# Last attention stage of a decoder kernel: queries in four column groups, a hand-placed order with half splits, the sink as a column, scaling on GpSimd

## The diff under test

The queries are projected in four groups of 256 columns in place of two of 512, and turned, normed and scored group by group. The steps of heads, high splits, low splits and output halves are listed one by one, and the tiles from the sixth of the stage on are split in halves. The negated sink is written into an extra column of the probabilities and is the starting value of the row minimum, so the exponential and its sum take it in. There are four buffers of probabilities in place of three. Scaling by the reciprocal runs on GpSimd. The first token block's probabilities are turned into the free ends of the score banks, and the copied transposes lie in another buffer.

```diff
-SW_GROUPS = [(1024, 256), (0, 512), (512, 512)]
+SW_GROUPS = [(1024, 256)] + [(256 * n, 256) for n in range(4)]
...
-        sw_probs = work[:, 0:2304].rearrange("p (b k s) -> p b k s", b=3, k=2)
-        sw_probsT = work[:, 2304:3840].rearrange("p (b k s) -> p b k s", b=2, k=2)
-        sw_squares = arena[:, 0:2560]
-        sw_rope = arena[:, 2560:4096]
+        sw_probs = work[:, 0:4 * 772].rearrange("p (b k s) -> p b k s", b=4, k=2)
+        sw_probsT = mix.rearrange("p t d -> p (t d)")[:, 0:1536].rearrange("p (b k s) -> p b k s", b=2, k=2)
+        sw_squares = arena[:, 0:2304]
+        sw_rope = arena[:, 2304:3584]
...
         def slide_order():
 
-            project = project_steps("sw")
-            out = project[:4] + [("k_norm",)] + project[4:6] + [("k_scale",), ("q_norm", 0)] + project[6:7]
-            out += [("k_turn",), ("q_turn", 0)] + project[7:8] + [("q_scale", 0), ("score", 0)] + project[8:9]
-            out += [("score", 1), ("scale", 0)] + project[9:]
-            out += [("turn", 0), ("q_norm", 1), ("score", 2), ("scale", 1), ("q_turn", 1), ("value", 0), ("turn", 1),
-                    ("score", 3), ("scale", 2)]
-            for u in range(1, 7):
-                if u == 1:
-                    out.append(("q_scale", 1))
-                out += [("value", u), ("out", u - 1), ("turn", u + 1)]
+            p = project_steps("sw")
+            out = [p[0], p[1], ("heads", 0, 0), ("heads", 0, 1), ("v_out",), ("hi", 2), ("k_norm",), p[2], ("heads", 1, 0),
+                   ("lo", 2), ("k_scale",), ("hi", 3), p[3], ("k_turn",), ("heads", 1, 1), ("lo", 3), ("q_norm", 1),
+                   p[4], ("q_turn", 1), ("heads", 2, 0), ("hi", 4), p[5], ("q_scale", 1), ("score", 0), ("heads", 2, 1),
+                   ("lo", 4), p[6], ("q_turn", 2), ("scale", 0), ("score", 1), ("heads", 3, 0), ("q_norm", 2),
+                   p[7], ("scale", 1), ("q_scale", 2), ("score", 2), ("heads", 3, 1), ("hi", 5, 0), ("q_norm", 3),
+                   ("turn", 0, 1), ("lo", 5, 0),
+                   p[8], ("turn", 0, 0), ("q_turn", 3), ("heads", 4, 0), ("scale", 2), ("score", 3), ("hi", 5, 1),
+                   ("turn", 1, 1), ("lo", 5, 1),
+                   p[9], ("turn", 1, 0), ("heads", 4, 1), ("value", 0), ("hi", 6, 0), ("q_scale", 3), ("scale", 3),
+                   ("lo", 6, 0), ("score", 4), ("q_turn", 4), ("q_norm", 4)]
+            for u in range(2, 8):
+                halves_ = (6 + (u - 1) // 2, (u - 1) % 2)
+                out += [("turn", u, 1), ("out", u - 2, 0), ("turn", u, 0), ("value", u - 1), ("hi", *halves_), ("out", u - 2, 1)]
+                if u + 2 < 8:
+                    out.append(("scale", u + 2))
+                if u == 2:
+                    out.append(("q_scale", 4))
+                out.append(("lo", *halves_))
                 if u + 3 < 8:
                     out.append(("score", u + 3))
-                if u + 2 < 8:
-                    out.append(("scale", u + 2))
-            return out + [("value", 7)]
+            return out + [("value", 7), ("hi", 9, 1), ("lo", 9, 1), ("out", 6, 0), ("out", 6, 1)]
...
             def slide_scores(u):
 
                 hf = u // 4
-                w.wait_ge(heads_v, ("k", 0))
-                w.wait_ge(heads_a, ("q", hf, u % 4 // 2))
+                w.wait_ge(heads_a, "k")
+                w.wait_ge(heads_a, ("q", 1 + u // 2))
                 wait_bank(4)
                 wait_bank(5)
                 for t in range(NT):
...
                 last.then_inc(*scored.inc(("sw", u)))
                 bank_free[4] = bank_free[5] = (topped, ("sw", u))
 
-            def slide_turn(u):
-                pr = sw_probs[:, u % 3]
+            def slide_turn(u, t):
+
+                pr = sw_probs[:, u % 4]
                 w.wait_ge(scaled, u)
-                for t, b in ((1, TURNED), (0, SUM)):
+                for b in ((4, 5), (TURNED,))[t]:
                     wait_bank(b)
-                    a, nk = SEEN[t]
-                    for k in range(2):
-                        for c in range(nk // P):
-                            last = e.transpose(ps[:, b, k * nk + c * P:k * nk + (c + 1) * P], pr[:, k, a + c * P:a + (c + 1) * P], ident)
-                    last.then_inc(*probs_turned.inc(("sw", u, t)))
-                    bank_free[b] = (probs_a if t else probs_v, ("sw", u))
+                for k in range(2):
+                    if t == 0:
+                        last = e.transpose(ps[:, 4 + k, 384:512], pr[:, k, 0:P], ident)
+                    else:
+                        for c in range(NT):
+                            last = e.transpose(ps[:, TURNED, k * S + c * P:k * S + c * P + P], pr[:, k, P + 1 + c * P:2 * P + 1 + c * P],
+                                               ident)
+                last.then_inc(*probs_turned.inc(("sw", u, t)))
+                if t == 0:
+                    bank_free[4] = bank_free[5] = (probs_v, ("sw", u))
+                else:
+                    bank_free[TURNED] = (probs_a, ("sw", u))
...
-            def slide_out(c0, n_chunks):
-                for n in range(2):
+            def slide_out(chunks, halves_):
+                for n in halves_:
                     for t in range(NT):
                         b = 2 * n + t
-                        for c in range(c0, c0 + n_chunks):
+                        for c in chunks:
                             tile_, k = o_tiles["sw"][c // 2], c % 2
...
+                if half_ is not None:
+                    k = slice(plan[n][0] // 2 * half_, plan[n][0] // 2 * (half_ + 1))
+                    w.wait_ge(d_slot[n % SLOTS], n)
+                    e.activation(hi[:, k], r[:, k], ACT.Copy).then_inc(*hi_split.inc(n if half_ else (n, 0)))
+                    return
...
             def slide_exps(u):
-                pr, st = sw_probs[:, u % 3], sw_stats[:, u % 3]
-                neg, den, extra, extra_e = (st[:, 4 * n:4 * n + 4] for n in (0, 1, 3, 4))
-                w.wait_ge(sink_summed, (u, "extra"))
-                e.activation(extra_e, extra, ACT.Exp).then_inc(*sink_exped.inc(u))
+
+                pr, st = sw_probs[:, u % 4], sw_stats[:, u % 4]
+                neg, den = st[:, 0:4], st[:, 4:8]
+                w.wait_ge(topped, ("sw", u))
                 for t in range(NT):
                     a, nk = SEEN[t]
                     for k in range(2):
-                        n = 2 * t + k
-                        last = e.activation(pr[:, k, a:a + nk], pr[:, k, a:a + nk], ACT.Exp, bias=neg[:, n:n + 1], scale=-1.0,
+                        n, s = 2 * t + k, slice(a + t, a + t + nk + 1)
+                        last = e.activation(pr[:, k, s], pr[:, k, s], ACT.Exp, bias=neg[:, n:n + 1], scale=-1.0,
                                             accum_out=den[:, n:n + 1])
...
+                    elif kind == "heads":
+                        slide_squares(*step[1:])
...
+                    elif kind == "hi":
+                        split(in_tiles["sw"][0][0] + step[1], *step[2:])
+                    elif kind in ("k_turn", "q_turn"):
+                        key, c = ("k", 8) if kind == "k_turn" else (("q", step[1]), 2 * step[1] - 2)
+                        w.wait_ge(heads_turned, key)
+                        e.activation(qkT[:, c:c + 2, :], ps[:, 3, :].rearrange("p (k s) -> p k s", k=2), ACT.Copy
+                                     ).then_inc(*heads_a.inc(key))
                     elif kind == "score":
                         slide_exps(step[1])
-                    elif kind == "turn":
+                    elif kind == "turn" and step[2] == 1:
                         slide_copy(step[1])
...
+                if half_ is not None:
+                    k = slice(plan[n][0] // 2 * half_, plan[n][0] // 2 * (half_ + 1))
+                    w.wait_ge(hi_split, n if half_ else (n, 0))
+                    e.tensor_tensor(lo[:, k], r[:, k], hi[:, k].bitcast(F32), ALU.subtract
+                                    ).then_inc(*lo_split.inc(n if half_ else (n, 0)))
+                    return
...
-                n, col, gvec = (2, 1024, qk_gain[:, HD:2 * HD]) if g == 0 else (8, 512 * (g - 1), qk_gain[:, 0:HD])
+                n, col, gvec = (2, 1024, qk_gain[:, HD:2 * HD]) if g == 0 else (4, 256 * (g - 1), qk_gain[:, 0:HD])
...
             def slide_tops(u):
-                pr, st = sw_probs[:, u % 3], sw_stats[:, u % 3]
-                neg, extra = st[:, 0:4], st[:, 12:16]
+                pr, neg = sw_probs[:, u % 4], sw_stats[:, u % 4, 0:4]
+                w.wait_ge(neg_sunk, "sinks")
+                if u >= 4:
+                    w.wait_ge(probs_turned, ("sw", u - 4, 0))
+
+                e.tensor_copy(view(pr[:, 0, P:P + 1], [[386, 2], [S + 1, 2]]), view(neg_sinks[:, 2 * u:2 * u + 2], [[1, 2], [0, 2]]))
                 w.wait_ge(scored, ("sw", u))
-                w.wait_ge(neg_sunk, "sinks")
-                w.wait_ge(heads_scaled, 1 + u // 4)
-                if u >= 3:
```

(133 more changed lines are left out.)

6 lines of the change are left out of this document (3 added, 3 removed).

## What the kernel has to compute

```python
q = rms_norm_2(q, q_gain); k = rms_norm_2(k, k_gain)
q = apply_partial_rope(q, ...); k = apply_partial_rope(k, ...)
scores = einsum(q, k_band) * HEAD_DIM ** -0.5
mask = (k_pos >= 0) & (k_pos <= q_pos) & (q_pos - k_pos < 128)
scores = where(mask, scores, -inf)
m = maximum(max(scores, -1), sink)
p = exp(scores - m)
probs = p / (sum(p, -1) + exp(sink - m))
o = einsum(probs, v_band)
return o @ w_out          # x = x + this, then the last feed-forward
```

## Baseline

| | |
|---|---|
| time, median of 3 runs | 1732.74 us (1731.2 to 1734.95) |
| the profiled execution: its time, its span | 1735.03 us, 1733.2 us |
| busy share of the span | TensorE 96%, VectorE 54%, ScalarE 45%, GpSimd 4% |
| the stage: last projections begin, output product ends | about 1426 and 1536 us |
| pace of back-to-back matmuls at the full clock | 0.227 us for 128x512, 0.119 us for 128x256 |
| one 128x2048 split: ScalarE, VectorE | 1.91 us, 2.29 us |
| scaling of the probabilities on VectorE | 8.8 us in the stage (32 instructions) |
| small operations for the sink | on VectorE 0.16 us each, three a unit; on ScalarE 0.20 us, one a unit |

### Its profile

One profiled execution on the slowest core, in us unless ns is written; L12 is line 12 of the kernel. 1 busy time (PEld: TensorE's weight loads), 2 busy tenths in 40 slices (PEclk: granted clock), 3 DMA queues, 4 the chain that ended last, 5 costly groups with the idle time before them and its releaser, 6 DMA issues.

```text
span 1733.2 us, 26022 instructions
## 1 busy us (share of the span) xinstructions
PE 1666.2 (96%) x11245; PEld 1511.1 (87%) x11245; DVE 940.5 (54%) x1214; ACT 774.3 (45%) x957; POOL 77.2 (4%) x114
## 2 busy tenths in 40 slices
PE   7999999999999999899999889999999997789999
PEld 6887999989889999899998779999999985579998
DVE  4565554565655555654564536555654556555454
ACT  4444434354444343534346645343544344454432
POOL 1110000020100000100000000000000001000000
PEclk9999999999999999999999999999999998799999
DMA  8422555652236555455554325555565553135652
GB/s 283 119 98 81 194 187 187 184 189 98 85 123 194 173 192 174 144 194 186 180 173 142 122 73 180 186 190 178 169 194 186 181 173 117 49 116 177 194 173 95
DMA packets 200604, 274.35 MB, mean 158 GB/s; under 512 B 14004, under 2 KB 160522, under 8 KB 200490
## 3 DMA queue, kind: packets, MB, share of 16 engines
q1 hardware_dynamic: 200350, 272.64, 48.8%
q10 hardware_dynamic: 140, 0.04, 0.0%
HBM read 271.53 MB, written 1.13 MB: 157 GB/s over the span
## 4 chain that ended last, share of the span: by engine, by line
PE 90%; DVE 5%; ACT 3%; issue 1%; DMA 1%; ACTq 0%; SPq 0%; DVEq 0%
PE ps L592 27%; PE ps L593 26%; PE ps L594 26%; PE ps L772 2%; PE ps L793 2%; DVE w_lo L1440 2%; PE ps L782 1%; ACT w_hi L1102 1%; PE ps L945 1%; DVE hT_lo L1449 1%; ACT work L1367 1%; DVE x L1551 0%; DVE work L1957 0%; PE ps L602 0%; DMA work<-in_t_table 0%
## 5 line engine op out<-in xcount | busy, mean ns | idle before, releaser
L1440 DVE TENSOR_TENSOR w_lo<-raw,w_hi 128x2048 fp32r<-128x2048 f32 (+1 forms) x252 | 576.2, 2288 | 507.3 <-ACT w_hi L1102 506.4
L592 PE MATMUL ps<-hT_hi,w_hi 128*128 128x256 f32 x2432 | 693.9, 285 | 0.0
L593 PE MATMUL ps<-hT_lo,w_hi 128*128 128x256 f32 x2432 | 688.4, 283 | 0.0
L594 PE MATMUL ps<-hT_hi,w_lo 128*128 128x256 f32 x2432 | 688.3, 283 | 0.0
L1102 ACT ACTIVATE w_hi<-raw 128x2048 fp32r<-128x2048 f32 (+1 forms) x252 | 480.7, 1909 | 419.4 <-PE ps L594 416.1
L592 PEld LDWEIGHTS ps<-hT_hi,w_hi 128*128 128x128 f32 x2432 | 466.2, 192 | 3.5 <-issue 0.5
L593 PEld LDWEIGHTS ps<-hT_lo,w_hi 128*128 128x128 f32 x2432 | 466.2, 192 | 3.3 <-issue 0.5
L594 PEld LDWEIGHTS ps<-hT_hi,w_lo 128*128 128x128 f32 x2432 | 466.2, 192 | 0.0
L592 PE MATMUL ps<-w_hi,ffT 128*128 128x512 f32 x528 | 208.9, 396 | 0.0
L593 PE MATMUL ps<-w_lo,ffT 128*128 128x512 f32 x528 | 208.6, 395 | 0.0
L594 PE MATMUL ps<-w_hi,ffT 128*128 128x512 f32 x528 | 208.5, 395 | 0.0
(11 more groups left out here) (187 smaller groups left out, 1200.2 us busy)
## 6 DMA issues: line engine op xcount, KB each, us to landing
raw<-in_ffn_w_gate_up SPq DMA_DIRECT2D x176, 512.0 KB, 4.8
raw<-in_ffn_w_down SPq DMA_DIRECT2D x44, 1024.0 KB, 4.8
raw<-in_w_gate SPq DMA_DIRECT2D x44, 512.0 KB, 4.0
raw<-in_w_up SPq DMA_DIRECT2D x44, 512.0 KB, 5.0
raw<-in_w_down SPq DMA_DIRECT2D x22, 1024.0 KB, 4.9
raw<-in_w_in SPq DMA_DIRECT2D x18, 1024.0 KB, 5.3
raw<-in_sb_w_in SPq DMA_DIRECT2D x12, 1024.0 KB, 5.1
raw<-in_w_o SPq DMA_DIRECT2D x16, 512.0 KB, 4.2
```

Of the source, the lines that this page charges most:

```text
L592: e.matmul(o, a_hi, b_hi, start=start, stop=False)
L593: e.matmul(o, a_hi, b_lo, start=False, stop=False)
L594: return e.matmul(o, a_lo, b_hi, start=False, stop=stop)
L1440: e.tensor_tensor(lo, r, hi.bitcast(F32), ALU.subtract).then_inc(*lo_split.inc(n))
```

## Expected

Waits between engines, not TensorE's throughput, bound the last attention stage: 105 us against a floor of about 66. About half of the 39 us would go, 8 in projections and 13 behind, giving 1712 us, between 1700 and 1729.

## On the chip

Change in run time: -1.3%.

The changed kernel takes 1711.12 us in the median of 4 runs (1708.27 to 1711.65), the kernel before on the same chips 1731.97 us. The ratio is 0.9872, 95% interval 0.9857 to 0.9887: 22.2 us faster by the ratio, and inside the range.

A forecast was written before the change was run, and what follows sets the result against it.

The forecast's parts named there:

- a floor for TensorE's work: Last attention stage: projections 22.8 us, output product 21.8, eight units of 2.41, turning 2.2; about 66 us at full clock.
- about half: Last attention stage: about half of 39 us of idle time and low clock goes, 8 us in projections, 13 behind.
- this wait: Behind the projections: units wait for whole splits, 1.91 us ScalarE then 2.29 us VectorE, before the values' 0.43 us copy.
- The relief of VectorE: Each unit loses three small VectorE operations and one ScalarE exponential; scaling, 8.8 us in the stage, leaves VectorE.
- some 2 us a unit: GpSimd in the last attention stage: should keep up, at 0.38 us median for one 128x128 scaling.
- The rival: GpSimd's scalings stretch to 2.5 us, 10 us a unit; stage ends near 1541 us, kernel about 1738; slower, chance 0.08.
- The low clock: Last attention stage: granted clock of 0.84 and 0.78, counted with idle time in the 39 us above TensorE's floor.
- The loop's term: Output loop behind the query projections: roughly 13 us of idle time and low clock goes.
- eight more: Query projections: eight more rounds of small rotary operations on VectorE, off TensorE's path once scores are spread out.

## Looking back

### Why the prediction was right, and which of its terms were not

The prediction said 1712 us: of the 39 us that the stage took above a floor for TensorE's work, about half would go, 8 us in the query projections and 13 us in the output loop behind them. The kernel took 1711.12 us, ratio 0.9872 (0.9857 to 0.9887), 22.2 us less.

**The main cause is the finer order of the output loop.** Undoing its two parts, half splits and the slack between turns, copies and values, put the changed kernel back to 1725.05 us (ratio 0.9962), 15.6 of the 22.2 us won. Half splits alone, put into the kernel before with nothing else, brought 11.6 us (ratio 0.9933). What happened there is a wait: every other unit's values on TensorE waited for a copy on VectorE, which stood behind a split of 1.91 us on ScalarE and then one of 2.29 us on VectorE. The prediction named this wait, and this step held. What it did not see is that the two parts partly replace each other. Undone one by one they lost 2.6 and 5.1 us, together 15.6. Inside the stage, counted in each profiled execution from the last transpose ahead of its first projection to the start of the eighth unit's values, it is 4.6 and 6.6 us, together 15.1.

**The relief of VectorE was counted as part of the gain; it is a small part.** With the scaling moved back to VectorE, 8.7 us more of its busy time in the stage, the changed kernel took 1711.31 us, the same within the intervals. Its profiled execution had reached the stage 2.2 us earlier, though, and inside the stage it was 3.2 us slower: a middle unit took 7.04 us in place of 6.52 us. With the loop's order undone, undoing all the relief, sink column too, cost 2.6 us more by the ratio, within the overlap of the intervals, and 3.0 us inside the stage. Scaling on GpSimd put alone into the kernel before gave 1731.12 us, ratio 0.9996 (0.9984 to 1.0008): four scalings take 3.00 us there in place of 1.1 us on VectorE, and the turns waited 6.4 us for them. VectorE was not full, 29.98 us busy of 60 in the loop of the kernel before; what mattered most was what its copy stood behind. The prediction counted three small VectorE operations of 0.16 us out of each unit for the sink, and left out what comes in for them: a copy of 0.19 us into the extra column, and masking that takes 0.24 us more a unit. On VectorE the sink column gives back almost all that it saves.

**GpSimd kept up, but its price was too low.** The prediction took 0.38 us for a 128x128 scaling, from an instruction that scales the identity into another tile, and some 2 us a unit. The in-place scaling of the probabilities took on average 0.60 us for 128x128 and 1.10 us for 128x256, 3.4 us a unit. The rival, a stretch to 10 us a unit, did not come, and a unit's 6.5 us had room for 3.4. Where no split ran on VectorE beside them the four took 3.01 us, with a half split beside them 3.53 us, and 4.57 us with a whole one in the kernel whose splits were made whole again. The Trainium skill, SBUF — State Buffer, section "Who interferes with whom", states that a VectorE instruction with two SBUF inputs contends with a GpSimd instruction that reads SBUF. The trace agrees in kind: a split reads two tiles of SBUF.

**The low clock was rightly counted into what could be won.** The prediction put idle time and low clock into one sum. TensorE was busy for 71.59 us in the stage after, for 81.38 us before, with slightly more matmuls, at a granted clock of 0.92 and then 1.00 in place of 0.84 and 0.78 (1 is 2.4 GHz, one half is 1.2 GHz). That the clock is a cause and not only a sign was shown by six matmuls that add zeros, put into each unit's wait in the kernel before: clock 1.00 from 1490 to 1530 us, and 1725.86 us, 7.3 us faster (ratio 0.9958, 0.9945 to 0.9972) with all splits whole. A pair of units took 14.4 us in place of 16.9 us. With twelve the clock was full too, but a unit's 2.88 us of added matmuls stood on the path and the time was that of the kernel before, 0.9997. The two parts of the gain therefore overlap: half splits shorten the wait, and with half splits alone the clock was 1.00 from 1482 to 1536 us. The Trainium skill, TensorE: Matmul & The Clock Gate, section "HAM oscillation — how this bites in real kernels", describes bursts of matmuls with waits between them that start at the half clock each time. The trace before agrees: from 1490 us on the values of a unit take 1.55 us behind a wait of 2.8 us or more, and 0.87 us behind none or a short one (0.6 us).

**The loop's term was too small.** In the profiled executions 5.0 us were won up to the values of the second unit and 19.0 us from there to the eighth. The new order has by then done about 2.9 us more of TensorE's work (an estimate from the paces of the kernel before), so by work done it is about 8 us in the projections, as forecast, and about 16 us in the loop in place of 13. The projection stretch has a cost that the prediction miscounted: four more rounds of gains and rotary operations than before (eight in place of four), not eight more. They are smaller, and VectorE is busy with them for 9.1 us in place of 6.2 us. With the loop's order and the relief undone, the kernel was still faster than the one before, by 4.0 us (ratio 0.9977, 0.9964 to 0.9991) and by 6.5 us inside the stage. This rest holds the four groups, the placement of splits and scores between the projections, four buffers in place of three, and the place of the turned probabilities; they were not told apart.

The sum came out within 1 us of the measured time, and part of that is luck: "about half" was a judgement and not a sum of causes, the loop gave more than its term, and the relief that stood beside it gave only about 3 us.

### What to carry to other kernels

Ask what the instruction that another engine waits for stands behind in its own engine's program; cutting the long neighbour in two brought 11.6 us here, where taking 8.7 us of work off that engine brought about 3 us. Undo the parts of a change in pairs too: two ways of hiding one wait look smaller one by one than together. Compare small effects inside the stage that they touch: up to 5 us of the total time here came from ahead of it. And price a wait of TensorE by the clock that it costs behind it, which was worth 7.3 us here on its own.

### What was not expected of the hardware

- More work made the kernel faster: six 128x128 float32 matmuls of zeros a unit, 0.24 us apart, raised the granted clock from 0.81 to 0.99 from 1482 to 1536 us and took off 7.3 us; twelve took off nothing that the total time shows.
- GpSimd scales a 128x128 float32 tile in 0.38 us (median) from one tile into another, and in 0.60 us in place; 128x256 takes 0.93 us in place (means of the kernel before with scaling on GpSimd alone, where no split runs beside them). The runs do not show why.
- The same four scalings, 3.0 us alone, take 3.53 us beside a VectorE split of 128x1024 (1.23 us) and 4.57 us beside one of 128x2048 (2.32 us).
- VectorE's masked minimum takes 0.54 us for 128x256 when it starts from a column of values, and 0.48 us when it starts from a constant. It is 0.54 us with the scaling on either engine, so GpSimd is not the reason, and 0.48 us again with the constant put back. Over a unit this gives back 0.24 us of what the sink column saves.
